# A dense feed-forward layer whose gate and up products hold the tokens as weights, with the silu rows transposed on TensorE

## The diff under test

Gate and up now hold 128 tokens (`act_hi`, `act_lo`) as the stationary operand and move 512 weight columns, which are gate and up of one unit side by side. One bank takes both results for a block of 128 tokens. The result has the tokens on partitions, so the hidden rows of a unit are transposed by four TensorE transposes (`dense_turn`) into the unit's first bank, from where ScalarE and VectorE split them. Silu and the multiply now take two instructions of 256 columns each in place of one of 512. The order of weight splits against `finish` and `split` is changed too, and in the last units a transposition stands between the two halves of a down product.

```diff
--- before.py
+++ after.py
@@ -407,18 +407,20 @@
 
 
 
-            finish, split = ops
-            c = 2
-            for s in range(-1, DENSE_UNITS):
-                if s >= 0:
-                    finish(s)
-                    split(s)
+            finish, turned = ops
+            chunk(2)
+            c = 3
+            for s in range(DENSE_UNITS):
+                finish(s)
+                if s + 1 < DENSE_UNITS:
                     chunk(c)
                     c += 1
+                chunk(c)
+                c += 1
+                turned(s)
                 if s + 2 < DENSE_UNITS:
                     chunk(c)
-                    chunk(c + 1)
-                    c += 2
+                    c += 1
 
 
 
@@ -469,26 +471,28 @@
 
             def finish(s):
                 act.wait_ge(used, gu_done(s))
-                act.activation(two(sg), bank[2 * (s % 2)][:], ACT.Silu).then_inc(silu_ready, 1)
-
-            def split(s):
-                act.wait_ge(hidden_ready, s + 1)
-                act.activation(two(sm_hi[:, s % SLOTS]), two(hid), ACT.Copy).then_inc(hidden_hi_made, 1)
-            return finish, split
+                for b in range(NB):
+                    ins = act.activation(sg[:, b, :], bank[2 * (s % 2) + b][:, 0:FW], ACT.Silu)
+                ins.then_inc(silu_ready, 1)
+
+            def turned(s):
+                act.wait_ge(hidden_turned, s + 1)
+                act.activation(two(sm_hi[:, s % SLOTS]), bank[2 * (s % 2)][:], ACT.Copy).then_inc(hidden_hi_made, 1)
+            return finish, turned
 
         def vec_dense_ops(dve):
 
             def finish(s):
                 dve.wait_ge(silu_ready, s + 1)
-                if s:
-                    dve.wait_ge(hidden_lo_made, s)
-                dve.tensor_tensor(two(hid), two(sg), bank[1 + 2 * (s % 2)][:], ALU.mult).then_inc(hidden_ready, 1)
-
-            def split(s):
+                for b in range(NB):
+                    ins = dve.tensor_tensor(hid[:, b, :], sg[:, b, :], bank[2 * (s % 2) + b][:, FW:2 * FW], ALU.mult)
+                ins.then_inc(hidden_ready, 1)
+
+            def turned(s):
                 dve.wait_ge(hidden_hi_made, s + 1)
-                dve.tensor_tensor(two(sm_lo[:, s % SLOTS]), two(hid), two(sm_hi[:, s % SLOTS]).bitcast(F32),
+                dve.tensor_tensor(two(sm_lo[:, s % SLOTS]), bank[2 * (s % 2)][:], two(sm_hi[:, s % SLOTS]).bitcast(F32),
                                   ALU.subtract).then_inc(hidden_lo_made, 1)
-            return finish, split
+            return finish, turned
 
 
 
@@ -859,7 +863,7 @@
                         act.activation(xg[1][:, b, :], left[:, b, :], ACT.Copy, scale=LIFT).then_inc(parts_made, 1)
 
             def unit_ops(j):
-                return act_unit_ops(act, DENSE_U + UNITS * j, UNITS * j,
+                return act_unit_ops(act, DENSE_U + UNITS * j, DENSE_U + UNITS * j,
                                     lambda s: nth(EXPERT0, EXPERT_ORDER.index(("gu", s, 1)), j) + 1)
 
             def gathered(j):
@@ -1321,41 +1325,45 @@
                 pe.matmul(o, a_h, b_l, start=False, stop=False, **k)
                 return pe.matmul(o, a_h, b_h, start=False, stop=stop, **k)
 
-            def dense_gate_up(s):
-
-                if s >= 2:
-                    pe.wait_ge(hidden_ready, s - 1)
-                for k in range(2):
-                    c = DENSE_ORDER.index(("gu", s, k))
-                    sl = chunk(FIRST["dense", 0], c)
+            def dense_gate_up(s, k):
+
+                sl = chunk(FIRST["dense", 0], DENSE_ORDER.index(("gu", s, k)))
+                for b in range(NB):
+                    m = slice(b * P, (b + 1) * P)
                     for kk in range(4):
                         kt = 4 * k + kk
-                        if s == 0 and kt % 2 == 0:
+                        if s == 0 and b == 0 and kt % 2 == 0:
                             pe.wait_ge(input_lo_made, 4 + kt // 2 + 1)
-                        for w in range(2):
-                            for j in range(2):
-                                o = bank[2 * (s % 2) + w][:, j * SEQ:(j + 1) * SEQ]
-                                m = slice((2 * kk + w) * FW + j * P, (2 * kk + w) * FW + (j + 1) * P)
-
-                                ins = three(o, w_hi[:, sl, m], w_lo[:, sl, m], act_hi[:, kt, :], act_lo[:, kt, :],
-                                            start=(kt == 0 and j == 0), stop=(kt == KT - 1), skip_group_check=True)
+                        n = slice(kk * 2 * FW, (kk + 1) * 2 * FW)
+                        ins = three(bank[2 * (s % 2) + b][:], act_hi[:, kt, m], act_lo[:, kt, m], w_hi[:, sl, n], w_lo[:, sl, n],
+                                    start=(kt == 0), stop=(kt == KT - 1))
+                ins.then_inc(used, 1)
+
+            def dense_turn(s):
+
+                pe.wait_ge(hidden_ready, s + 1)
+                for j in range(2):
+                    for b in range(NB):
+                        ins = pe.transpose(bank[2 * (s % 2)][:, j * SEQ + b * P:j * SEQ + (b + 1) * P],
+                                           hid[:, b, j * P:(j + 1) * P], ident[:])
+                ins.then_inc(hidden_turned, 1)
+
+            def dense_down(s, b):
+
+                sl = chunk(FIRST["dense", 0], DENSE_ORDER.index(("down", s, 0)))
+                if b == 0:
+                    pe.wait_ge(hidden_lo_made, s + 1)
+                m = slice(b * P, (b + 1) * P)
+                for j in range(2):
+                    for n in range(2):
+                        w = slice(j * D + 512 * n, j * D + 512 * (n + 1))
+                        ins = three(bank[4 + 2 * b + n][:], sm_hi[:, s % SLOTS, j, m], sm_lo[:, s % SLOTS, j, m],
+                                    w_hi[:, sl, w], w_lo[:, sl, w], start=(s == 0 and j == 0),
+                                    stop=(s == DENSE_UNITS - 1 and j == 1))
+                if b == 0 and s == DENSE_UNITS - 1:
+                    ins.then_inc(first_block_summed, 1)
+                if b:
                     ins.then_inc(used, 1)
-
-            def dense_down(s):
-
-                sl = chunk(FIRST["dense", 0], DENSE_ORDER.index(("down", s, 0)))
-                pe.wait_ge(hidden_lo_made, s + 1)
-                for b in range(NB):
-                    for j in range(2):
-                        m = slice(b * P, (b + 1) * P)
-                        for n in range(2):
-                            w = slice(j * D + 512 * n, j * D + 512 * (n + 1))
-                            ins = three(bank[4 + 2 * b + n][:], sm_hi[:, s % SLOTS, j, m], sm_lo[:, s % SLOTS, j, m],
-                                        w_hi[:, sl, w], w_lo[:, sl, w], start=(s == 0 and j == 0),
-                                        stop=(s == DENSE_UNITS - 1 and j == 1))
-                    if b == 0 and s == DENSE_UNITS - 1:
-                        ins.then_inc(first_block_summed, 1)
-                ins.then_inc(used, 1)
 
             def expert_products(u0, i):
 
@@ -1622,11 +1630,18 @@
                         ins.then_inc(first_block_summed, 1)
                 norm_turn(2 * l + 1)
                 if l == 0:
-                    for s in range(DENSE_UNITS + 1):
-                        if s < DENSE_UNITS:
-                            dense_gate_up(s)
+                    for s in range(DENSE_UNITS):
+                        dense_gate_up(s, 0)
                         if s:
-                            dense_down(s - 1)
+                            dense_turn(s - 1)
+                        dense_gate_up(s, 1)
+                        if s:
+                            dense_down(s - 1, 0)
+                            if s == DENSE_UNITS - 1:
+                                dense_turn(s)
+                            dense_down(s - 1, 1)
+                    for b in range(NB):
+                        dense_down(DENSE_UNITS - 1, b)
 
 
             pe.wait_ge(router_split, 1)
```

## The computation

```python
def swiglu(t, wg, wu, wd):
    return (jax.nn.silu(t @ wg) * (t @ wu)) @ wd

# layer 0: t is (256, 1024), wg and wu are (1024, 2816), wd is (2816, 1024), all float32
# layer 1: the same form per expert, top-2 of 8 experts, width 1792
```

## Baseline

| | before |
|---|---|
| median of 3 runs | 945.56 us (945.2 to 946.16) |
| profiled execution: its own time / its span | 947.16 us / 945.1 us |
| TensorE (PE) busy | 898.0 us, 95% |
| VectorE (DVE) / ScalarE (ACT) busy | 723.3 us, 77% / 593.3 us, 63% |
| chain of waits, share of PE | 89% |
| `w_hi` of a 128x2048 chunk on ACT, mean | 1902 ns (x224) |
| `w_lo` of such a chunk on DVE, mean | 2270 ns (x224) |
| copy of 128x256 from a bank on ACT (L503), mean | 386 ns (x56) |
| one transposition of the expert part on PE (L1383), median | 281 ns (x112) |
| 111.0 to 288.9 us: PE / DVE / ACT busy of 177.90 us | 177.66 / 84.20 / 70.88 us |

### Its profile

The page is one execution under the profiler, slowest core; times in us unless marked ns, Lnnn a source line. Parts: engine busy times, 40 slices in busy tenths (PEclk is TensorE's granted clock), DMA queues, the critical chain, the costliest instruction groups (busy, mean ns, idle before and its releaser), DMA issues.

```text
span 945.1 us, 14251 instructions
## 1 busy us (share of the span) xinstructions
PE 898.0 (95%) x5045; PEld 776.3 (82%) x5045; DVE 723.3 (77%) x884; ACT 593.3 (63%) x687; POOL 52.9 (6%) x80
## 2 busy tenths in 40 slices
PE   7998899999998998959999999999999999999995
PEld 6986799999997996747888888888888888888883
DVE  5777544454444686667999999999999999999985
ACT  7567444443333449456787786777867767778672
POOL 2132000000000105100000000000000000000000
PEclk9999999999999999978999999999999999999998
DMA  9508455555553442525999999999999999999961
GB/s 310 232 6 273 136 179 189 193 195 178 171 168 107 158 151 90 157 61 185 364 355 342 346 349 355 348 342 357 351 331 354 347 347 350 344 354 352 340 233 44
DMA packets 174226, 237.35 MB, mean 251 GB/s; under 512 B 9846, under 2 KB 149212, under 8 KB 174188
## 3 DMA queue, kind: packets, MB, share of 16 engines
q1 hardware_dynamic: 173868, 236.23, 74.4%
q0 software_dynamic: 176, 0.56, 0.2%
q10 hardware_dynamic: 144, 0.04, 0.0%
HBM read 235.75 MB, written 1.05 MB: 251 GB/s over the span
## 4 chain that ended last, share of the span: by engine, by line
PE 89%; DVE 4%; ACT 4%; issue 1%; POOL 1%; ACTq 0%; POOLq 0%; DVEq 0%
PE bank L1320 28%; PE bank L1322 27%; PE bank L1321 27%; PE bank L1666 2%; PE bank L1383 1%; PE bank L1677 1%; PE bank L1678 1%; ACT pr L795 1%; ACT xn L672 1%; DVE w_lo L918 1%; DVE xs L927 1%; POOL mean L608 0%; DVE xn L923 0%; ACT w_hi L668 0%; DVE act_lo L937 0%
## 5 line engine op out<-in xcount | busy, mean ns | idle before, releaser
L918 DVE TENSOR_TENSOR w_lo<-raw,w_hi 128x2048 fp32r<-128x2048 f32 (+3 forms) x224 | 507.2, 2270 | 128.2 <-ACT w_hi L668 127.8
L668 ACT ACTIVATE w_hi<-raw 128x2048 fp32r<-128x2048 f32 (+3 forms) x224 | 425.1, 1902 | 143.3 <-PE bank L1322 142.6
L1320 PE MATMUL bank<-w_hi,act_lo 128*128 128x512 f32 (+1 forms) x544 | 214.8, 395 | 11.9 <-DVE act_lo L1099 5.9
L1322 PE MATMUL bank<-w_hi,act_hi 128*128 128x512 f32 (+1 forms) x544 | 213.1, 392 | 0.0
L1321 PE MATMUL bank<-w_lo,act_hi 128*128 128x512 f32 (+1 forms) x544 | 213.0, 392 | 0.0
L1320 PE MATMUL bank<-act_hi,w_lo 128*128 128x256 f32 x480 | 137.2, 286 | 1.3 <-DVE act_lo L937 1.3
L1321 PE MATMUL bank<-act_lo,w_hi 128*128 128x256 f32 x480 | 136.6, 284 | 0.0
L1322 PE MATMUL bank<-act_hi,w_hi 128*128 128x256 f32 x480 | 136.5, 284 | 0.0
L1320 PE MATMUL bank<-w_hi,sm_lo 128*128 128x512 f32 (+1 forms) x336 | 135.7, 404 | 0.7 <-DVE w_lo L918 0.7
L1320 PEld LDWEIGHTS bank<-w_hi,act_lo 128*128 128x128 f32 x544 | 103.8, 191 | 35.1 <-issue 13.2
L1322 PE MATMUL bank<-w_hi,sm_hi 128*128 128x512 f32 (+1 forms) x336 | 130.8, 389 | 0.0
(11 more groups left out here) (220 smaller groups left out, 763.9 us busy)
## 6 DMA issues: line engine op xcount, KB each, us to landing
raw<-in_expert_w_gate SPq DMA_DIRECT2D x112, 512.0 KB, 5.3
raw<-in_expert_w_up SPq DMA_DIRECT2D x112, 512.0 KB, 6.7
raw<-in_expert_w_down SPq DMA_DIRECT2D x112, 512.0 KB, 5.6
raw<-in_dense_w_gate SPq DMA_DIRECT2D x22, 512.0 KB, 4.0
raw<-in_dense_w_up SPq DMA_DIRECT2D x22, 512.0 KB, 5.0
raw<-in_dense_w_down SPq DMA_DIRECT2D x22, 512.0 KB, 4.4
raw<-in_w_in SPq DMA_DIRECT2D x16, 512.0 KB, 6.7
raw<-in_w_out SPq DMA_DIRECT2D x16, 512.0 KB, 5.0
```

Source lines behind the costliest of these rows:

```text
L668: act.activation(w_hi[:, split_slot(first, c), 0:width], raw[:, raw_slot(first, c), 0:width], ACT.Copy).then_inc(hi_made, 1)
L918: dve.tensor_tensor(w_lo[:, s, 0:width], raw[:, raw_slot(first, c), 0:width], w_hi[:, s, 0:width].bitcast(F32), ALU.subtract).then_inc(lo_ ...
L1320: pe.matmul(o, a_l, b_h, start=start, stop=False, **k)
L1322: return pe.matmul(o, a_h, b_h, start=False, stop=stop, **k)
```

## Timing with the edit

The edit hardly moved the run time (-0.46%).

| | before | after |
|---|---|---|
| first comparison, median | 945.88 us (5 runs, 945.2 to 946.16) | 941.12 us (5 runs, 940.24 to 942.99) |
| ratio to before, 95% interval | | 0.9954 (0.994 to 0.9969) |
| repeated later, median | 945.78 us (35 runs, 942.37 to 948.31) | 941.39 us (12 runs, 940.52 to 944.4) |
| ratio to before, 95% interval | | 0.9961 (0.9949 to 0.9973) |
| profiled execution: its time / its span | 947.16 / 945.1 us | 942.99 / 941.1 us |

The changed kernel is 4.8 us faster in the first comparison and 4.4 us in the second, by medians.

A forecast was written before the change was run, and what follows sets the result against it. The prediction took TensorE to bound the dense layer; 6.4 us saved in gate and up, less 4.6 for transposes, plus 0.4 at the layer's end, gave about 2.2 us less: 943.4 us, range 941.6 to 945.6.

The forecast's parts named there:

- TensorE bounds the layer and the other engines have slack: Dense layer, 111.0 to 288.9 us: TensorE busy 177.66 of 177.90 us, VectorE and ScalarE less than half of it.
- Gate and up 0.58 us less per unit, 6.4 us in all: Dense layer's gate and up: 48 matmuls of 512 columns replace 96 of 256, 11.52 to 10.94 us per unit, eleven units.
- Ten turns at 0.46 us, 4.6 us more: Dense layer: four transposes per unit cost about 0.46 us; ten of eleven such groups stand in TensorE's full stream.
- The end of the layer gains 0.4 us: Last dense unit: last down product starts about 5.9 us after the last gate product, before 6.4; last turn hidden.
- The sum, 2.2 us less: Whole kernel: 6.4 us saved in gate and up, 4.6 us added by transposes, 0.4 us gained at the layer's end.
- Nothing is lost or won behind the layer: After the dense layer: none of the 2.2 us is lost later, as the expert part simply starts sooner.
- The predicted time, 943.4 us: Whole kernel after the change: about 2.2 us less, range 941.6 to 945.6 us; chance 0.55 of over 0.2% faster.

## Afterwards

### Why the time came out as it did, and where the prediction missed

**The main cause.** In the dense layer TensorE has no gap, and its stream became shorter: from the second sum of the mixer to the first sum after the layer it took 194.23 us in both traces of the kernel before and 191.40 and 191.38 us in both of the changed one, 2.84 us less. Every matmul costs a little beside its columns. The 256-column ones start 0.120 us apart and the 512-column ones 0.2271 us, so gate and up of a unit, 96 matmuls before and 48 after, fell from 11.52 to 10.90 us. With the tokens still held but each wide matmul issued as two of 256 columns, a unit took 17.42 us in place of 16.80 and the kernel 948.16 us: it is the smaller number of matmuls, each with the load of its stationary operand, that pays, and not which operand is held. The transposes give back 0.44 us per unit; with every group done twice a unit took 17.22 us and the kernel 945.51 us. By medians the kernel became 4.8 and 4.4 us faster, so 1.6 to 1.9 us of that are not in the layer; the part on the scatter says what is known of them.

The page "TensorE: Matmul & The Clock Gate" of the Trainium skill, in the section "Wait — 56ns, not 53.3ns?", gives a fixed cost per matmul of about 2.5 ns that shows only at 2.4 GHz. The traces agree with the form of this rule: at the lower level, 1.2 GHz, the wide ones start 0.427 us apart and the narrow ones 0.214 us, which are their columns alone (512/1.2 and 256/1.2 ns), and only at the upper level something is added. In size they differ, and the measurement decides: 0.120 us less 256/2.4 ns is 13.3 ns, 0.2271 us less 512/2.4 ns is 13.8 ns.

**Point by point.**

- *TensorE bounds the layer and the other engines have slack*: right. After the change the trace shows no idle wait of TensorE between 115 and 294 us; the units are 16.80 us long to 0.01 us.
- *Gate and up 0.58 us less per unit, 6.4 us in all*: right in mechanism, a little small. It was 0.62 us in ten units and 0.49 us in the first, part of which ran at the lower clock where the wider form saves nothing: 6.7 us.
- *Ten turns at 0.46 us, 4.6 us more*: 0.44 us each, 4.4 us.
- *The end of the layer gains 0.4 us, as the last down product waits for a chain of splits that ends about 5.9 us after the last gate product, and the last turn disappears in that wait*: 0.58 us, and the 5.9 us were luck. The chain ended 5.58 us after it (290.92 against 285.34 us). TensorE was then still busy with the down product of the unit before and the last turn, 24 x 0.2271 + 0.44 = 5.89 us, and so the last down product started after 5.91 us, in place of 6.37 us, without a wait; the turn was paid in full. The other 0.12 us lie between the start of the last down product and the sum (3.06 us before, 2.94 after): a stream without a wait spares the slow restart. With the new order of the last splits alone, in the old kernel, the trace gained 0.7 us, and there the down product did wait for the chain.
- *The sum, 2.2 us less*: the layer itself gave 2.84 us (6.7 - 4.4 + 0.58 is 2.9). The direction holds, and so do the two large terms; the three small errors all point the same way, and in a difference they make a quarter of the result.
- *Nothing is lost or won behind the layer*: right for these two kernels, 647.02 us from there to the end before and 646.91 us after. But the kernel before with only the last splits reordered took 644.5 us over the same code, without a dip of the clock that both others had from 305 to 315 us (1.00 in place of 0.83).
- *The predicted time, 943.4 us, with 941.6 us as its lower bound*: wrong. The medians were 941.12 and 941.39 us, a gain of 4.8 and 4.4 us, below the range. The step that failed is the last one, from the sum to the time and its range: it put all that lies outside the layer at nothing. It took the 1 us between three runs of before (945.2 to 946.16) for the scatter, where 64 later ones spread over 6 us, and had no term for TensorE's granted clock. The terms of the layer were 0.6 us too small in all; set right they give 942.7 us, which lies inside the range. The rest of the 4.8 us, 1.9 us, is not in the layer: the prediction had nothing for it.

**The scatter.** Of 64 later executions of the kernel before, the lowest took 942.37 us and the highest 948.31 us, and the time goes with the mean granted clock of the execution: 947.13 us on average at 0.980 (15 executions), 943.1 us at 0.988 (5). Over all of them the mean is 945.39 us at a mean clock of 0.9830, and over 17 executions of the changed kernel 941.72 us at 0.9843: 3.7 us apart, with about 0.7 us of uncertainty (twice the root of 1.61²/64 + 1.15²/17). The medians of the same executions are 4.4 us apart, as the times of neither kernel lie evenly around their mean, and those of the first five runs of each 4.8 us. So of the 4.8 us, 2.84 us are the dense layer, 0.8 us more stand between the means, hardly beyond their uncertainty, and the last 1.1 us are what medians of few and uneven times add.

Whether the 0.8 us go with the clock is not shown. One straight line of time against clock, fitted to the five kernels with an offset for each, falls 0.54 us per 0.001 of clock and puts the changed kernel 3.0 us below the one before at equal clock, which would leave about 0.7 us to the clock. But the two kernels differ by only 0.0013 in mean clock, and the dip between 10 and 20 us, which the traces of the kernel before have and those of the changed one have not, alone takes 0.0019 off the mean and costs no time that the traces show.

A single dip was seen at work: with the splits of the last unit reordered and all code ahead of it as before, TensorE kept its full clock at the start of the dense layer (1.00 from 110 to 115 us, where the kernel before had 0.66), and from the second mixer sum to the first silu took 19.18 us in place of 20.66 us. The page "TensorE: Matmul & The Clock Gate" of the Trainium skill, in the section "What's actually happening", says that the window over which the clock's gate watches TensorE runs freely, and that one kernel therefore shows different stretches at the lower level in different runs. The traces agree that the stretches differ (0.66 and 1.00 behind the same code); that the window runs freely no run here can show.

**What stays open.** Whether the change itself makes such dips rarer is not settled, and neither is the 0.8 us between the means that the layer does not explain. The kernel before with only the last splits reordered had a higher mean clock still, 0.9857 over 12 executions (0.9836 over 17 for the kernel before on the same chip), so a high clock is not tied to the new form of the products. A dip between 10 and 20 us stood in all three traces of the old form and in none of the four of the new; it cost nothing that shows, since the second sum of the mixer came at 104.1 us on average either way, though single traces lay up to 1.3 us from that.

### What to carry to other kernels

Where TensorE's stream has no gaps, count matmuls as well as columns: two of 256 columns cost 13 ns more than one of 512, here 0.62 us for every 48 pairs, and transposes needed for the wider form are paid in the same stream, 0.44 us for four. Before a transpose or a split is said to hide in a wait, add up the engine's own stream up to that point: here it was longer than the chain it was said to wait for, 5.89 against 5.58 us. When the forecast gain is a difference of such terms, read the pitches (distances of starts) over long stretches: 0.228 us, read over 23 steps just behind the narrow matmuls, against 0.2271 us over 70 steps made 0.4 us in the sum. Compare the traces between two fixed points of the work, as spans mix in what other stretches do. Take the range from many executions, with the mean granted clock beside each time; three runs within 1 us say little where a dip of 1.5 us comes or stays away.

### What was not expected of the hardware

- The stretch of the dense layer repeated to 0.02 us in two traces of each kernel (194.23 and 194.23, 191.40 and 191.38 us), all four with the dip at its start, while whole executions of one program differed by up to 6 us.
- The fixed cost of a matmul with its load in these float32 streams is 13 to 14 ns at the upper clock level (0.120 us less 256/2.4 ns, 0.2271 us less 512/2.4 ns) and under 1 ns at the lower one (0.214 and 0.427 us).
- The same code went through the start of the dense layer once with the clock kept (19.18 us from the mixer's second sum to the first silu) and twice with it halved (20.66 and 20.67 us), 1.5 us apart. The first was on another chip than the second of the two others.
- A matmul stream that restarts after transposes or a wait has its first step longer than the others: 0.31 to 0.34 us in place of 0.23 us, so after the change at 288.42 us (0.31) and before it at 295.02 us (0.34).
